# Dilated-window and neighbourhood attention with two heads at once, one on each half of the TensorE rows

## What was changed

Each pair of heads is taken together. The queries and keys of the even head lie in rows 0 to 63, those of the odd head in rows 64 to 127, with no zero padding; one score matmul works on 64 rows, and the two heads' matmuls stand next to each other in the program and write to two neighbouring banks. The keys of a block are split into two halves of 64 partitions. The mask tables are laid out by these halves, and each half is added by a 64-row matmul with the identity or a crossed identity, only on the queries that its keys can reach. Values are multiplied in two phases: in the first the lower key half serves the even head while the upper half serves the odd one, in the second the other way round; each phase waits for the one before by a semaphore. Groups are ordered so that one quarter of the queries (one accumulator bank for each head) is completed at a time. One exponential now takes the same group of two heads. In branch B, VectorE multiplies the odd head's output by the reciprocal denominators and GpSimd the even head's, each by halves of the sequence.

```diff
+B_HALF_ROWS = (((0, 8), (0, 12)), ((5, 16), (9, 20)), ((13, 24), (17, 28)), ((21, 32), (25, 32)))
...
+Group = collections.namedtuple("Group", "bank units masks values")
+
+
+def a_half(rel, half, zone):
+
+    lo, hi = rel
+    return (lo, min(hi, 2 * zone)) if half == 0 else (max(lo, 0), hi)
+
+
+def a_far(b):
+    units = [(0, p, (p * 128, ((1, 128),)), 128 * (p % 4), 128) for p in range(4 * b, 4 * b + 4)]
+    masks = [[(512 + 64, ((0, 4), (1, 64)), 64, ((128, 4), (1, 64)))], [(512, ((0, 4), (1, 64)), 0, ((128, 4), (1, 64)))]]
+    values = [[(0, p, (128 * (p % 4), ((1, 128),)), (128 * (p % 4), ((1, 128),))) for p in range(4 * b, 4 * b + 4)] for half in range(2)]
+    return Group(b, units, masks, values)
+
+
+def a_mid(b, ks):
+    units, masks, values, col = [], [[], []], [[], []], 0
+    for k in ks:
+        lo, hi = (-16 if k else 0), (48 if k < 3 else 32)
+        n = hi - lo
+        units.append((2, b * 4 + k, (b * 512 + 32 * k + lo, ((128, 4), (1, n))), col, 4 * n))
+        for half in range(2):
+            zones = [z for z in ((-16, 16), (0, 32))[half] if lo <= z < hi]
+            masks[half].append((256 + zones[0] + 16, ((64, 4), (32, len(zones)), (1, 16)), col + zones[0] - lo, ((n, 4), (32, len(zones)), (1, 16))))
+            u0, u1 = a_half((lo, hi), half, 16)
+            values[half].append((2, b * 4 + k, (col + u0 - lo, ((n, 4), (1, u1 - u0))), (32 * k + u0, ((128, 4), (1, u1 - u0)))))
+        col += 4 * n
+    return Group(b, units, masks, values)
+
+
...
+def a_near(b, ms):
+    units, values, col = [], [[], []], 0
...
 def a_groups():
+    groups = []
+    for pair in ((0, 1), (2, 3)):
+        for b in pair:
+            groups += [a_far(b), a_mid(b, (0, 1)), a_mid(b, (2, 3))]
+        for b in pair:
+            groups += [a_near(b, range(0, 8)), a_near(b, range(8, 16))]
+    return groups
...
-LOOK = 4
+LOOK = 2
...
-    G_d = dram("G", [8, 128, NTB])
+    G_d = dram("G", [4, 128, NTB])
...
-    qt = [[at("q%d%s" % (hp, "eo"[e]), 65536 + 8192 * hp + 4096 * e, [128, S], BF16) for e in range(2)] for hp in range(4)]
+    qt = [at("q%d" % hp, 81920 + 4096 * hp, [128, S], BF16) for hp in range(4)]
...
     def pe_scores(pe, s, mixer, n):
-        h, i = n // NG[mixer], n % NG[mixer]
-        hp, e = h // 2, h % 2
-        b, g = F["sc", s, mixer, n]
-        pe.wait_ge(s_free[b], g)
+
+        hp, i = n // NG[mixer], n % NG[mixer]
+        for e in range(2):
+            b, g = F["sc", s, mixer, n, e]
+            if g:
+                pe.wait_ge(s_free[b], g)
         if mixer == 0 and i == 0:
-            pe.wait_ge(*table_loaded(s, h))
-        if mixer == 1 and e == 0 and i in FIRST[1:]:
+            pe.wait_ge(*table_loaded(s, hp))
+        if mixer == 1 and i in FIRST[1:]:
             pe.wait_ge(s_kc[FIRST.index(i) == 1], s * 4 + hp + 1)
-        col = 0
-        for order, block, _, queries, nq, (m0, mdims), pieces in GROUPS[mixer][i]:
+        b = F["sc", s, mixer, n, 0][0]
+        for order, block, queries, col, nq in GROUPS[mixer][i].units:
             keys = (kt[hp], k1, k4[hp % 2])[order]
-            pe.matmul(bank(b, col, nq), lhsT=keys[:, block * 128:(block + 1) * 128], rhs=tap(qt[hp][e], S, *queries), start=True, stop=False, skip_group_check=True)
-            add = tap(band, 640, m0, mdims) if mixer else tap(tabs[h % 3], NTB, m0, mdims)
-            mm = pe.matmul(bank(b, col, nq), lhsT=identb[:], rhs=add, start=False, stop=True, skip_group_check=True)
-            col += nq
-        if n % 2:
-            mm.then_inc(s_full[b], 1)
-
-    def pe_weighted(pe, s, mixer, n, touched):
-        h, i = n // NG[mixer], n % NG[mixer]
-        hp, e = h // 2, h % 2
-        if n % 2 == 0:
-            pe.wait_ge(*freed(("sc", s, mixer, n)))
-        if mixer == 0 and e == 0 and i == 0:
-            pe.wait_ge(s_vb[hp], 16 * (s + 1))
-        if mixer == 1 and e == 0:
-            order, _, block = GROUPS[1][i][0][:3]
-            if i == FIRST[1]:
-                pe.wait_ge(s_va[hp % 2], 16 * (s * 2 + hp // 2 + 1))
-            elif order == 2 and block % 4 == 0:
-                pe.wait_ge(s_vm[hp % 2][block // 4], 16 * (s * 2 + hp // 2 + 1))
-        ex = expb[group_index(s, mixer, n) // 2 % NEXP]
-        col = n % 2 * 512
-        for order, _, block, queries, nq, mask, pieces in GROUPS[mixer][i]:
-            v = (v16, v1[hp % 2], v4[hp % 2])[order] if mixer else vb
-            row, v0 = (3072, block * 192) if order else (12288, block * 768 + hp * 192) if mixer else (12288, (hp * 16 + block) * 192)
-            for b, p0, np_, (o0, odims) in pieces:
-                first = b not in touched
-                if first:
-                    touched.add(b)
-                    pe.wait_ge(s_free[b], F["acc", s, mixer, h, b][1])
-                mm = pe.matmul(bankap(b, o0, odims), lhsT=tap(v, row, v0 + e * 64, [(1, 128)]), rhs=ex[:, col + p0:col + p0 + np_],
-                               start=first, stop=True, skip_group_check=True)
-            col += nq
-        mm.then_inc(s_pv, 1)
+            for e in range(2):
+                pe.matmul(bank(b + e, col, nq), lhsT=keys[64 * e:64 * e + 64, block * 128:(block + 1) * 128], rhs=tap(qt[hp], S, *queries, 64 * e, 64),
+                          start=col == 0, stop=False, skip_group_check=True)
+
+    def pe_masks(pe, s, mixer, n):
+
+        hp, i = n // NG[mixer], n % NG[mixer]
+        b = F["sc", s, mixer, n, 0][0]
+        t, row = (band, 1280) if mixer else (tabs[hp % 2], NTB)
+        for half, masks in enumerate(GROUPS[mixer][i].masks):
+            for m0, mdims, c0, cdims in masks:
+                last = [pe.matmul(bankap(b + e, c0, cdims), lhsT=(identb if e == half else identx)[64 * e:64 * e + 64, :],
+                                  rhs=tap(t, row, (640 * half if mixer else 0) + m0, mdims, 64 * e, 64), start=False, stop=True, skip_group_check=True)
+                        for e in range(2)]
+        for mm in last:
+            mm.then_inc(s_full[b + 1], 1)
+
+    def pe_values(pe, s, mixer, n, phase):
+
+        hp, i = n // NG[mixer], n % NG[mixer]
+        group = GROUPS[mixer][i]
+        if phase == 1:
+            pe.wait_ge(s_pv0, 2 * (group_index(s, mixer, n) + 1))
+        else:
+            pe.wait_ge(*freed(("sc", s, mixer, n, 0)))
+            if group_index(s, mixer, n):
+                pe.wait_ge(s_pv, 2 * group_index(s, mixer, n))
+            if mixer == 0 and i == 0:
+                pe.wait_ge(s_vb[hp], 16 * (s + 1))
+            if mixer == 1:
+                order, block = group.units[0][:2]
+                if i == FIRST[1]:
+                    pe.wait_ge(s_va[hp % 2], 16 * (s * 2 + hp // 2 + 1))
+                elif order == 2 and block % 4 == 0:
+                    pe.wait_ge(s_vm[hp % 2][block // 4], 16 * (s * 2 + hp // 2 + 1))
+        first = i in OPENS[mixer] and phase == 0
+        if first:
+            for e in range(2):
+                b, g = F["acc", s, mixer, 2 * hp + e, group.bank]
+                if g:
+                    pe.wait_ge(s_free[b], g)
+        ex = expb[group_index(s, mixer, n) % NEXP]
+        last, opened = {}, set()
+        for pair in zip(*group.values):
+            for half, (order, block, (e0, edims), (o0, odims)) in enumerate(pair):
+                e = half ^ phase
+                b = F["acc", s, mixer, 2 * hp + e, group.bank][0]
+                v = (v16, v1[hp % 2], v4[hp % 2])[order] if mixer else vb
+                row, v0 = (3072, block * 192) if order else (12288, block * 768 + hp * 192) if mixer else (12288, (hp * 16 + block) * 192)
+                last[half] = pe.matmul(bankap(b, o0, odims), lhsT=tap(v, row, v0 + e * 64, [(1, 128)], 64 * half, 64),
+                                       rhs=tap(ex, 1024, e * 512 + e0, edims, 64 * half, 64), start=first and e not in opened, stop=True, skip_group_check=True)
+                opened.add(e)
+        for mm in last.values():
+            mm.then_inc((s_pv0, s_pv)[phase], 1)
...
-        touched = set()
-        for n in range(0, 8 * NG[mixer] + LOOK, 2):
-            if n < 8 * NG[mixer]:
+        for n in range(4 * NG[mixer] + LOOK):
+            j = n - LOOK
+            if n < 4 * NG[mixer]:
                 pe_scores(pe, s, mixer, n)
-                pe_scores(pe, s, mixer, n + 1)
-            j = n + 1 - LOOK
             if j >= 0:
-                pe_weighted(pe, s, mixer, j - 1, touched)
-                pe_weighted(pe, s, mixer, j, touched)
-                if j % NG[mixer] == NG[mixer] - 1:
-                    touched = set()
-                    pe_mod_place(pe, s, ("head", mixer, j // NG[mixer]))
+                pe_values(pe, s, mixer, j, 0)
+            if n < 4 * NG[mixer]:
+                pe_masks(pe, s, mixer, n)
+            if j >= 0:
+                pe_values(pe, s, mixer, j, 1)
+                if (j + 1) % (NG[mixer] // 2) == 0:
+                    pe_mod_place(pe, s, ("half", mixer, j // (NG[mixer] // 2)))
...
+    def att_b(eng, s, k, e):
+
+        hp, x = k // 2, k % 2
```

(198 more changed lines are left out.)

283 lines of the change are left out of this document (124 added, 159 removed).

## What the kernel has to compute

```python
DILATED_PATTERNS = ((128, 1), (512, 4), (2048, 16))

def _dilated_mixture_attention(q, k, v):          # branch A
    for window, dil in DILATED_PATTERNS:          # |j| <= 64 keys each way at stride dil
        half = window // (2 * dil)
        ...                                        # s = q.k/8, banded; p = exp(s - m); o = p.v / den; lse
    w = jax.nn.softmax(jnp.stack(lses), axis=0)
    out = jnp.einsum("pbsh,pbshd->bshd", w, jnp.stack(outs).astype(jnp.float32))

def _neighbourhood_attention(q, k, v, rpb):       # branch B, 32 x 64 grid, window 8 rows x 16 columns
    def one_row(r):
        s = jnp.einsum("bnqhd,binkhd->bhnqik", qr, kr) * scale + bias[None]   # bias from rpb
        s = jnp.where(col_ok, s, NEG_INF)
        p = jax.nn.softmax(s, axis=-1)
        return jnp.einsum("bnqik,binkhd->bnqhd", p, vr)

def _token_mixer(h, w_in, rpb, w_branch_a, w_branch_b, w_out):
    qa, ka, va, qb, kb, vb, ga, gb = split(h @ w_in)
    ya = _dilated_mixture_attention(rope(qa), rope(ka), va) @ w_branch_a
    yb = _neighbourhood_attention(qb, kb, vb, rpb) @ w_branch_b
    return (sigmoid(ga) * ya + sigmoid(gb) * yb) @ w_out
```

## The kernel as it stood

| | |
|---|---|
| time, median of 3 runs | 3387.5 us (3386.03 to 3425.16) |
| profiled execution, slowest core's span | 3400.9 us (cores 3357.4 to 3400.9 us) |
| granted TensorE clock, mean of the slowest core | 0.972 |
| PE busy | 3116.9 us, 92% of the span, 18692 matmuls |
| VectorE, ScalarE, GpSimd busy | 1800.2, 1441.5, 752.6 us |
| attention of branch B, first and last sequence | 187 to 292 us, 2415 to 2490 us |
| attention of branch A, first and last sequence | 380 to 493 us, 2578 to 2688 us |

### Profiler output for the unedited kernel

One profiled execution on the slowest core, in us unless ns is written; L12 is line 12 of the kernel. 1 busy time (PEld: TensorE's weight loads), 2 busy tenths in 40 slices (PEclk: granted clock), 3 DMA queues, 4 the chain that ended last, 5 costly groups with the idle time before them and its releaser, 6 DMA issues.

```text
span 3400.9 us, 52691 instructions; the slowest of 8 cores (3357.4 to 3400.9 us)
## 1 busy us (share of the span) xinstructions
PE 3116.9 (92%) x18692; PEld 1612.6 (47%) x18692; DVE 1800.2 (53%) x2422; ACT 1441.5 (42%) x1939; POOL 752.6 (22%) x470
## 2 busy tenths in 40 slices
PE   2879899979999989999997999995999999799999
PEld 1344584434444435577443444442547644344444
DVE  2422345657776543335566777552333456677732
ACT  2343473335443215456334444321546633454421
POOL 2413210013332011321002433101132101233310
PEclk9989899989999989999998999997999999899999
DMA  7784645332424773336243341677334724233142
GB/s 163 153 174 109 142 98 143 73 108 38 87 41 106 195 195 99 84 102 147 85 107 80 50 74 32 165 192 150 85 84 103 174 59 109 62 62 63 32 118 106
DMA packets 234637, 361.13 MB, mean 106 GB/s; under 512 B 163968, under 2 KB 176784, under 8 KB 227344
## 3 DMA queue, kind: packets, MB, share of 16 engines
q1 hardware_dynamic: 213072, 240.59, 25.5%
q0 software_dynamic: 20736, 116.04, 19.9%
q10 hardware_dynamic: 576, 1.12, 0.1%
HBM read 373.71 MB, written 76.75 MB: 132 GB/s over the span
## 4 chain that ended last, share of the span: by engine, by line
PE 71%; DMA 12%; DVE 6%; ACT 5%; issue 4%; POOL 2%; SPq 1%; DVEq 0%; ACTq 0%; POOLq 0%
PE ps L724 27%; PE ps L572 10%; PE ps L698 8%; DMA x_next<-x 4%; PE ps L676 4%; PE ps L691 4%; PE ps L599 4%; PE ps L747 4%; PE ps L629 3%; PE ps L601 3%; PE ps L560 3%; ACT squares L793 1%; DMA y<-x 1%; DVE h_rows L1025 1%; DVE x_next L1021 1%
## 5 line engine op out<-in xcount | busy, mean ns | idle before, releaser
L724 PE MATMUL ps<-hT,w_up 128*128 128x512 bf16 x4224 | 918.4, 381 | 5.5 <-ACTq L444 5.5
L724 PEld LDWEIGHTS ps<-hT,w_up 128*128 128x128 bf16 x4224 | 414.6, 98 | 508.7 <-issue 14.6
L1207 DVE SCALAR_TENSOR_TENSOR t_val<-ps,spt,t_val 128x384 f32<-128x384 f32 (+3 forms) x528 | 359.7, 744 | 199.1 <-ACT t_val L928 191.9
L838 ACT ACTIVATE exp<-ps 128x1024 bf16<-128x1024 f32 (+7 forms) x432 | 381.2, 889 | 179.8 <-PE ps L601 165.6
L1260 POOL TENSOR_TENSOR gT<-t_gate,t_val 128x1024 bf16<-128x1024 f32 x132 | 308.6, 2353 | 423.5 <-DVE t_gate L1207 401.4
L747 PE MATMUL ps<-w_down,gT 128*128 128x512 bf16 x1824 | 394.3, 379 | 3.3 <-DMA w_down<-w_down 2.4
L1207 DVE SCALAR_TENSOR_TENSOR t_gate<-ps,spt,t_gate 128x384 f32<-128x384 f32 (+3 forms) x528 | 359.6, 744 | 30.8 <-ACT t_gate L928 23.2
L698 PE MATMUL ps<-hT,w_gate 128*128 128x512 bf16 x1536 | 346.7, 379 | 0.0
L572 PE MATMUL ps<-hT,w_qk 128*128 128x512 bf16 x1536 | 332.5, 379 | 0.0
L747 PEld LDWEIGHTS ps<-w_down,gT 128*128 128x128 bf16 x1824 | 178.2, 98 | 219.5 <-issue 5.2
L928 ACT ACTIVATE t_gate<-ps,spt 128x1024 f32<-128x1024 f32 x132 | 158.5, 1204 | 229.9 <-POOL gT L1260 174.3
(11 more groups left out here) (185 smaller groups left out, 3651.2 us busy)
## 6 DMA issues: line engine op xcount, KB each, us to landing
w_up<-w_up POOLq DMA_DIRECT2D x66, 512.0 KB, 6.2
x_merge<-x SPq DMA_DIRECT2D x48, 512.0 KB, 5.4
x<-x_merge SPq DMA_DIRECT2D x48, 512.0 KB, 2.7
x<-x SPq DMA_DIRECT2D x48, 512.0 KB, 3.5
y<-x SPq DMA_DIRECT2D x48, 512.0 KB, 4.5
x_next<-x SPq DMA_DIRECT2D x32, 512.0 KB, 4.3
rden<-rden_rows SPq DMA_DIRECT2D x24, 512.0 KB, 6.3
w_gate<-w_gate POOLq DMA_DIRECT2D x24, 512.0 KB, 9.2
```

Of the source, the lines that this page charges most:

```text
L724: i = pe.matmul(bank(4 * half + tcn), lhsT=wup[u % 3][:, half * 1024 + k * 128:half * 1024 + k * 128 + 128], rhs=hT[:, k * S + tcn * 512:k ...
L838: act.activation(out=tap(expb[p % NEXP], 1024, 0, [(512, 2), (1, cols)]), in_=bankap(b, 0, [(512, 2), (1, cols)]), func=AF.Exp, scale=0.12 ...
L1207: return dve.scalar_tensor_tensor(out=t[:, lo:hi], in0=bank(b, src, hi - lo), scalar=w, in1=t[:, lo:hi], op0=ALU.mult, op1=ALU.add)
```

## Timing with the edit

Run time went up by 3.1%.

The change made the kernel slower: 3502.2 us median against 3386.8 us, a ratio of 1.031 (95% interval 1.023 to 1.039). The profiled execution spans 3495.9 us on its slowest core (before: 3400.9 us). Ratios, and the times given for the experiments, are of fast runs alone, since some runs show a lower granted clock on the cores of one die or both and take longer (one of the four of the changed kernel, 3820.5 us; without it its median is 3497.4 us).

The account below looks back on a forecast made before the run. TensorE was taken to bound the six attention stages, with ScalarE a second bound in A. Savings of 15 us in two B stages, 5 in the first and 10 per A, less a few at the start, gave 3325 us, range 3250 to 3430.

Parts of the forecast that it names:

- The halves stream together: Attention stages: a pair's two 64-row matmuls overlap, so stream falls to 40 us in B and 66 in A.
- strongest way to the other side: Attention stages: halves hardly overlap, or drains between phases eat the gain; 3550 us; slower had chance 0.19.
- The price of more matmuls: TensorE in attention: 30 ns per matmul as floor, some 50 us in B and 85 to 100 in A.
- Waits between value phases: TensorE's value matmuls: new waits between phases may add about 0.1 us to many groups.
- ScalarE as the next bound: A stages: exponentials and reciprocal passes hardly shrink, so ScalarE needs about 94 us, a second bound.
- Terms of the sum: Six attention stages: 15 us less in each later B, 5 in the first, 10 in each A; 65 in all.

## Looking back

### Why the prediction was wrong

The forecast was 3325 us, faster by 62; the kernel took 3502 us, slower by 115. The main cause is that TensorE's supply of instructions runs dry in the attention stages. Pauses of over 0.8 us between matmuls rose from 2.7 to 31.0 us in the last A stage and from 4.4 to 15.6 us in the last B stage, and by 104 us over all six stages, while the stages grew by 103 us. Pauses that no semaphore ended went from 0.1 to 128 us over the six stages, and in 118 us of them a packet of instructions had landed 1.2 to 1.8 us before TensorE went on. That the streams' gain of 34 us in A and 19 us in B did not show besides is due to shorter gaps, which grew by 32 and 20 us; these are explained only in part.

- **The halves stream together: right.** The prediction took 40 us of stream in B and 66 in A if two 64-row matmuls overlap. Counted so at the full clock, the columns make 39.6 and 61.7 us, and most pairs do start within 5 to 22 ns of each other. Its strongest way to the other side, halves that hardly overlap or drains between the phases, at 3550 us, came near the measured time by luck, as neither is what cost the time.
- **The price of more matmuls: the step that failed.** It took the 30 ns at which 3-column matmuls follow each other as the price of an instruction, 50 us for B's 1,600 matmuls and 85 to 100 us for A's 2,880. Paired 64-row matmuls follow each other faster than that, 16 of them in 0.19 us, some 12 ns each. The forecast left out what it takes to bring the instructions in, a term that it put at nothing. Less their pauses the last A stage took 105 us and the last B stage 71, against 100 and 60 foreseen. Bursts of short matmuls use up instructions faster than they arrive: they come as 16 KB packets through the DMA engines, 23 in an A stage where the kernel before needed 13. When data loads filled the engines, no packet moved for 7.5 us and TensorE stood still for 3.8 us in the middle of a stage, with no semaphore to wait for. Cutting branch A's matmuls of the kernel before in two, same columns, no wait added, slowed its later A stages from 110 to 125 us. Taking data loads away from the changed A stage cut its pauses from 31 to 18 us and the stage from 136 to 122. And with a quarter of branch A's columns, 46 us less to stream at the full clock, it went from 136 to 132 us only, although the granted clock was 0.51 in place of 0.87.
- **Waits between value phases: named, sized about right, and not the cause.** The prediction gave them 0.1 us in many groups. Without them (and with wrong keys in the second phase) the kernel was still 2.9% slower than the one before, against 3.1% with them. The last A stage fell by 4 us, as pauses took back half of the 10 us that the gaps lost. Put back on counts already reached, they cost nothing measurable.
- **ScalarE as the next bound: not reached.** The 94 us foreseen are 88 busy us in A, but ScalarE stood 48.5 us of the stage waiting for the masks of the next group.
- **The clock: not foreseen, and its share is open.** It fell from 0.98 to 0.87 in the last A stage, in which TensorE now stops often; with data loads taken away and fewer pauses it was 0.94 as a mean of the cores, where the changed kernel had 0.88. Counted at the granted clock the columns take 13 us more than at the full one in the last A stage, before the change 1 us; this is an estimate, and it may be part of the 32 us by which the short gaps grew. But when the clock rose to 0.94 and this surplus fell to 6 us, the short gaps stayed at 42 us.
- **Terms of the sum.** For B the prediction gave 60 us later and 5 us off the first; measured were 86 to 87, and 4 us off the first (98 to 94 us). In the first B stage the kernel before already stood still for 21 us, 13 of them for the tables from DRAM. After the change it stood still for 19 us, but 17 of these are without a semaphore: the supply of instructions took the place of the tables. For A it gave 100 us; measured were 136 to 148.

What stays open is how the short gaps of the changed A stage (44 us) divide up. The steps from scores to values hold 13 us of them, those from values to scores 11 and those from masks to values 7; without the phase waits they held 6, 13 and 1. At the first two TensorE also waits for ScalarE; how much is that and how much the time to run through several waits in a row, no run took apart.

### What to carry to other kernels

When matmuls are split or packed, count TensorE's instructions per microsecond beside its columns: here 3,072 matmuls and weight loads in 110 us ran with almost no pause, 5,120 in 126 us lost 12 us, and 5,760 in a shorter stream lost 31. Look in the page for the packets of the queue "instruction" and for idle time released by "issue" within a group, and at what the data queues do at that moment. Packing that takes away a third of the columns but makes two to three times the matmuls did not pay with matmuls of 32 to 336 columns; whether it does with longer ones no run here shows. If only part of a group is packed, each change between 64 and 128 rows costs about 0.1 us too.

### What the runs showed of the hardware

- TensorE's instructions come in 16 KB packets on a DMA queue, and they wait behind data: the longest stop of a core was 1.4 to 2.5 us in a stage with little traffic, 3.6 to 5.0 us in one with much. TensorE went on 1.2 to 1.8 us after such a packet had landed.
- At a change from 128-row to 64-row matmuls 0.22 us passed in the median, from 64 to 128 rows 0.12 us, waits for other engines included, against 0.003 us in the kernel before, without a change; nine in ten of the changes took about 0.10 us or more.
- Two 64-row matmuls on different halves and banks run side by side: 8 of 128 columns started within 0.18 us, 16 of 48 columns within 0.19 us.
- Waits on counts already reached cost nothing that could be measured (a ratio of 1.027 to the kernel before, against 1.029 without them), though there were two in each of 408 groups.
